# Low halves of the dense weights moved from GpSimd to VectorE in a hybrid decoder layer

### What is the reference?

```python
# x, mem (1, 256, 1024) float32; D_MODEL 1024, 4 heads, 32 experts, top 4
h = rms_norm(x, norm_mix)
z = h @ w_in                                   # 1024 -> 5120
u_pool, u_lru, u_gelu, g_a, g_b = split(z)     # 1024 columns each
y_a = pool_mixer(u_pool, w_pool_group, pool_scale) @ w_pool_proj   # means over 2, 4, 8, 16 tokens
xr = causal_depthwise_conv(u_lru, conv_w, conv_b)                  # width 4
hr = rg_lru(xr, ...)                           # two sigmoid gates per head, decay, linear scan in time
y_b = (hr * gelu(u_gelu)) @ w_lru_proj
x = x + (sigmoid(g_a) * y_a + sigmoid(g_b) * y_b) @ w_mix_out
x = x + cross_attention(rms_norm(x, norm_xattn), rms_norm(mem, norm_mem), w_q, w_kv, w_o)
x = x + moe(rms_norm(x, norm_moe), ...)        # softmax router, top 4 of 32 clamped SwiGLU experts
out = rms_norm(x, norm_final)
```

### Which lines change?

The loop over the chunks leaves GpSimd's program. VectorE gets a helper that forms all low halves up to a named chunk, in order, each as one subtraction over 2048 columns, and calls to it stand at fixed places between its other steps. What a call waits for is the high half of its chunk. The low half of the merged activations (`m_f`) is formed in the same turn as its merge, behind the weights' low half, where it was one turn later before. The cut diff:

```diff
...
         def _(pool):
             pool.dma_start(bgu_sb[:], bgu).then_inc(S["in_bgu"], 16)
-            for m, n in enumerate(SPLIT_CHUNKS):
-                if m == 0:
-                    continue
-                if m == 1:
-                    pool.wait_ge(S["dense_lo_ready"], 1)
-                pool.wait_ge(S["dense_hi_ready"], m + 1)
-                nc.gpsimd.tensor_tensor(wlo[m % SPL][:, :], raw[:, n % RAW, :],
-                                        whi[m % SPL][:, :].bitcast(F32), ALU.subtract)\
-                    .then_inc(S["dense_lo_ready"], 1)
             pool.wait_ge(S["yb_done"], 1)
...
+            next_low = [0]
+
+            def low_weights(name, j):
+
+                last = SPLIT_CHUNKS.index(DENSE[name] + j)
+                while next_low[0] <= last:
+                    m = next_low[0]
+                    dve.wait_ge(S["dense_hi_ready"], m + 1)
+                    V.tensor_tensor(wlo[m % SPL][:, :], raw[:, SPLIT_CHUNKS[m] % RAW, :],
+                                    whi[m % SPL][:, :].bitcast(F32), ALU.subtract).then_inc(S["dense_lo_ready"], 1)
+                    next_low[0] += 1
+
             dve.wait_ge(S["in_cst"], 32)
             lam0 = col[:, COL["lru_lambda"]:COL["lru_lambda"] + KT]
             link(V.scalar_tensor_tensor(lam_mag, lam0, -1.0, lam0, ALU.mult, ALU.max))
...
                 "p (a b) -> p a b", a=2)).then_inc(S["dve_seq"], 1)
             seq[0] += 1
             normalise(0, res, xs_rows)
-            dve.wait_ge(S["dense_hi_ready"], 1)
-            V.tensor_tensor(wlo[0][:, :], raw[:, 0, :], whi[0][:, :].bitcast(F32), ALU.subtract)\
-                .then_inc(S["dense_lo_ready"], 1)
+            low_weights("lrux", 0)
             low_from_psum("xT", "h", "norm_mix")
+            low_weights("lrux", 2)
 
             dve.wait_ge(S["lam_exp"], 1)
             link(V.tensor_scalar(lam_s, lam_y, 2.0, None, ALU.add))
...
             link(V.scalar_tensor_tensor(lam_c, lam_p, -16.0, lam_z, ALU.mult, ALU.add))
             dve.sem_inc(S["lam_done"], 1)
             link(V.memset(u_lru[:, :, 0:PAD], 0.0))
-            units("lrux", 4, lambda j, b: V.tensor_copy(
-                u_lru[:, 2 * j:2 * j + 2, PAD:], two(b)).then_inc(S["freed_dve"], 1))
+            for j in range(4):
+                evacuate("lrux", j, lambda j, b: V.tensor_copy(
+                    u_lru[:, 2 * j:2 * j + 2, PAD:], two(b)).then_inc(S["freed_dve"], 1))
+                low_weights(*(("lrux", 3), ("pool", 0), ("pool", 1), ("pool", 2))[j])
             dve.wait_ge(S["freed_dve"], evacuated(UNIT["lrux"] + 3)[1])
             for tap in range(CONV):
                 shift = PAD - (CONV - 1) + tap
...
                         ins.then_inc(S["dve_seq"], 1)
                         seq[0] += 1
                 if tap < CONV - 1:
+                    low_weights(*(("pool", 3), ("gelu", 0), ("gelu", 1))[tap])
                     dve.wait_ge(S["dve_seq"], seq[0])
 
             dve.wait_ge(S["xr_done"], KT)
             dve.wait_ge(S["freed_act"], evacuated(UNIT["pool"] + 3)[1])
             end = PAD + T
             link(V.tensor_tensor(win_a[:, 0:8, 2:end], u_pool[:, 0:8, 2:end], u_pool[:, 0:8, 1:end - 1], ALU.add))
+            low_weights("gelu", 2)
             link(V.tensor_tensor(win_b[:, 2:8, 4:end], win_a[:, 2:8, 4:end], win_a[:, 2:8, 2:end - 2], ALU.add))
             link(V.tensor_tensor(win_a[:, 4:8, 8:end], win_b[:, 4:8, 8:end], win_b[:, 4:8, 4:end - 4], ALU.add))
             link(V.tensor_tensor(win_b[:, 6:8, 16:end], win_a[:, 6:8, 16:end], win_a[:, 6:8, 8:end - 8], ALU.add))
+            low_weights("gelu", 3)
             for g, w in enumerate(WINDOWS):
                 src = (win_a, win_b)[g % 2]
                 early = src[:, 2 * g:2 * g + 2, PAD:2 * PAD]
...
                 link(V.scalar_tensor_tensor(pool_f[:, 2 * g:2 * g + 2, :], src[:, 2 * g:2 * g + 2, PAD:], 1.0 / w,
                                             u_pool[:, 2 * g:2 * g + 2, PAD:], ALU.mult, ALU.subtract))
             dve.sem_inc(S["pool_done"], 1)
+            low_weights("ga", 1)
 
             dve.wait_ge(S["freed_act"], evacuated(UNIT["gelu"] + 3)[1])
             link(V.tensor_tensor(gtmp_f, gelu_f, gelu_f, ALU.mult))
             link(V.tensor_scalar(gtmp_f, gtmp_f, 0.044715, 1.0, ALU.mult, ALU.add))
             V.tensor_tensor(gtmp_f, gtmp_f, gelu_f, ALU.mult).then_inc(S["gelu_arg"], 1)
+            low_weights("ga", 2)
 
             def scaled(j, b):
                 for k in (2 * j, 2 * j + 1):
...
             link(V.tensor_tensor(r_f, a_f, a_f, ALU.mult))
             link(V.scalar_tensor_tensor(b_f, r_f, 1.0, b_f, ALU.add, ALU.mult))
             V.tensor_scalar(b_f, b_f, 0.0, None, ALU.min).then_inc(S["inner_done"], 1)
+            low_weights("ga", 3)
             dve.wait_ge(S["freed_act"], evacuated(UNIT["rx"] + 3)[1])
             dve.wait_ge(S["mult_done"], 1)
             link(V.memset(b_f[:, :, 0:1], 1.0))
             link(V.tensor_tensor(b_f, b_f, i_f, ALU.mult))
             link(V.tensor_tensor(b_f, b_f, xr_f, ALU.mult))
+            low_weights("gb", 0)
             for k in range(KT):
                 V.tensor_tensor_scan(hs_f[:, k, :], a_f[:, k, :], b_f[:, k, :], 0.0, ALU.mult, ALU.add)\
                     .then_inc(S["scan_done"], 1)
 
+            low_weights("gb", 1)
             dve.wait_ge(S["scan_done"], KT)
             link(V.tensor_tensor(hs_f, hs_f, gelu_f, ALU.mult))
             dve.wait_ge(S["gelu_sig"], 1)
             V.tensor_tensor(hs_f, hs_f, gtmp_f, ALU.mult).then_inc(S["yb_done"], 1)
+            low_weights("gb", 2)
             for j in range(4):
                 low_of(pool_f, "pool", j)
+            low_weights("pp", 2)
             for j in range(4):
                 low_of(hs_f, "lru", j)
 
             dve.wait_ge(S["freed_act"], evacuated(UNIT["ga"] + 3)[1])
-            units("pp", 4, lambda j, b: V.tensor_tensor(
-                m_f[:, 2 * j:2 * j + 2, :], siga_f[:, 2 * j:2 * j + 2, :], two(b), ALU.mult)
-                .then_inc(S["freed_dve"], 1))
+            for j in range(4):
+                evacuate("pp", j, lambda j, b: V.tensor_tensor(
+                    m_f[:, 2 * j:2 * j + 2, :], siga_f[:, 2 * j:2 * j + 2, :], two(b), ALU.mult)
+                    .then_inc(S["freed_dve"], 1))
+                if j < 3:
+                    low_weights(*(("pp", 3), ("lp", 0), ("lp", 1))[j])
             normalise(1, mem_rows, mem_rows)
+            low_weights("lp", 2)
 
             def merge(j, b):
                 t2 = sigb_f[:, 2 * j:2 * j + 2, :]
...
             dve.wait_ge(S["freed_act"], evacuated(UNIT["gb"] + 3)[1])
             for j in range(4):
                 evacuate("lp", j, merge)
-                if j:
-                    low_of(m_f, "merged", j - 1)
-            low_of(m_f, "merged", 3)
+                low_weights(*(("lp", 3), ("mix", 0), ("mix", 1), ("mix", 2))[j])
+                low_of(m_f, "merged", j)
             low_from_psum("memT", "mem", "norm_mem")
+            low_weights("ka", 1)
 
             def onto_residual(j, b):
 
                 part = res[:, j // 2, (j % 2) * BANK:(j % 2 + 1) * BANK]
                 V.tensor_tensor(part, part, b, ALU.add).then_inc(S["freed_dve"], 1)
             units("mix", 4, onto_residual)
+            low_weights("kb", 0)
             normalise(2, res, xn_rows)
+            low_weights("kb", 1)
             units("ka", 2, copied(k_f))
+            low_weights("q", 0)
             low_from_psum("x1T", "xn", "norm_xattn")
-            units("kb", 2, copied(k_f[:, KT // 2:, :]))
-            units("q", 4, copied(q_f))
+            for j in range(2):
+                evacuate("kb", j, copied(k_f[:, KT // 2:, :]))
+                low_weights("q", 1 + j)
+            for j in range(4):
+                evacuate("q", j, copied(q_f))
+                low_weights(*(("q", 3), ("v", 0), ("v", 1), ("v", 2))[j])
 
...
+            low_weights("o", 1)
             for j in (1, 3):
...
             low_from_psum("oT", "attn", None)
+            low_weights("o", 3)
             units("o", 4, onto_residual)
```

### Where does the old version spend its time?

How to read it: one execution, slowest core, us unless ns; L and a number is a source line. 1 busy time by engine, 2 the same in 40 slices (tenths; PEclk the granted TensorE clock), 3 DMA queues, 4 the chain that set the end, 5 groups by cost and what they waited for, 6 DMA issues and landing times.

```text
span 1323.0 us, 18583 instructions
## 1 busy us (share of the span) xinstructions
PE 1204.0 (91%) x7545; PEld 626.3 (47%) x7545; DVE 485.9 (37%) x705; ACT 249.0 (19%) x347; POOL 238.5 (18%) x73
## 2 busy tenths in 40 slices
PE   6996999999969999998899999988999999989996
PEld 6996999998733333333333333333333333333332
DVE  6995976313223322232222222322222223222224
ACT  5427644535320100001000000000000000000002
POOL 5843786976230000000000000000000000000000
PEclk9997989999868999999999999999999999999999
DMA  7533453644968999999999999999999999999991
GB/s 283 188 123 141 146 220 135 220 171 147 350 247 356 429 428 428 429 428 429 429 428 429 428 429 429 429 428 429 429 428 428 429 428 429 428 428 429 429 428 79
DMA packets 36527, 461.25 MB, mean 349 GB/s; under 512 B 4224, under 2 KB 4240, under 8 KB 5392
## 3 DMA queue, kind: packets, MB, share of 16 engines
q1 hardware_dynamic: 36000, 459.82, 83.7%
q0 software_dynamic: 208, 0.54, 0.1%
q10 hardware_dynamic: 288, 0.45, 0.1%
HBM read 459.74 MB, written 1.05 MB: 348 GB/s over the span
## 4 chain that ended last, share of the span: by engine, by line
DMA 51%; PE 41%; DVE 4%; ACT 1%; issue 1%; SPq 0%; DVEq 0%; ACTq 0%
DMA late<-in_w_gate_up 50%; PE ps L1181 17%; PE ps L1064 4%; PE ps L1065 4%; PE ps L1066 4%; PE ps L1083 2%; PE ps L1085 2%; PE ps L1084 2%; PE ps L1099 2%; DVE act_lo L689 1%; PE ps L1232 1%; DVE s L781 1%; PE ps L1206 1%; DMA raw<-in_dense 1%; PE ps L1240 1%
## 5 line engine op out<-in xcount | busy, mean ns | idle before, releaser
L1181 PE MATMUL ps<-late,s 128*64 128x512 f32 x1128 | 517.0, 601 | 65.9 <-DMA late<-in_w_gate_up 64.9
L1182 PE MATMUL ps<-late,s 128*64 128x512 f32 x1128 | 517.0, 601 | 0.0
L1181 PEld LDWEIGHTS ps<-late,s 128*64 128x64 f32 x1128 | 144.0, 137 | 393.5 <-issue 256.3
L370 POOL TENSOR_TENSOR wlo<-raw,whi 128x2048 fp32r<-128x2048 f32 x47 | 225.6, 4812 | 116.1 <-ACT whi L449 116.1
L959 DVE TENSOR_TENSOR res<-res,ps 128x1024 f32<-128x1024 f32 x66 | 80.6, 1221 | 266.7 <-PE ps L1232 266.6
L1064 PE MATMUL ps<-act_hi,whi 128*128 128x256 f32 x576 | 165.5, 287 | 6.8 <-issue 4.6
L1065 PE MATMUL ps<-act_lo,whi 128*128 128x256 f32 x576 | 164.9, 286 | 0.0
L1066 PE MATMUL ps<-act_hi,wlo 128*128 128x256 f32 x576 | 164.7, 286 | 0.0
L1182 PEld LDWEIGHTS ps<-late,s 128*64 128x64 f32 x1128 | 144.0, 137 | 0.0
L598 ACT ACTIVATE s<-ps 128x512 f32<-128x512 f32 x64 | 34.7, 594 | 574.6 <-PE ps L1182 574.6
L1181 PE MATMUL ps<-raw,s 128*64 128x512 f32 x272 | 123.9, 598 | 0.0
(11 more groups left out here) (176 smaller groups left out, 1116.0 us busy)
## 6 DMA issues: line engine op xcount, KB each, us to landing
late<-in_w_gate_up SPq DMA_DIRECT2D x125, 2048.0 KB, 25.5
raw<-in_w_down SPq DMA_DIRECT2D x32, 2048.0 KB, 25.6
raw<-in_dense SPq DMA_DIRECT2D x51, 1024.0 KB, 4.8
late<-in_w_down SPq DMA_DIRECT2D x16, 2048.0 KB, 25.3
s<-in_w_down SPq DMA_DIRECT2D x16, 2048.0 KB, 25.3
raw<-in_w_gate_up SPq DMA_DIRECT2D x2, 2048.0 KB, 8.2
s<-in_w_gate_up SPq DMA_DIRECT2D x1, 2048.0 KB, 13.5
res<-in_x SPq DMA_DIRECT2D x2, 512.0 KB, 5.1
```

Of the source, the lines that this page charges most:

```text
L370: nc.gpsimd.tensor_tensor(wlo[m % SPL][:, :], raw[:, n % RAW, :], whi[m % SPL][:, :].bitcast(F32), ALU.subtract)\
L1181: nc.tensor.matmul(ps[0:SLOTS, bank, :], x_tile, lower, start=start, stop=stop)
L1182: return nc.tensor.matmul(ps[SLOTS:P, bank, :], x_tile, upper, start=start, stop=stop)
```

### What were the times without the change?

| | before |
|---|---|
| time, median of 3 runs | 1324.38 us (1324.0 to 1324.81) |
| profiled execution: its time, span | 1324.83 us, 1323.0 us |
| TensorE (PE) busy | 1204.0 us, 91% |
| VectorE (DVE) busy | 485.9 us, 37% |
| ScalarE (ACT) busy | 249.0 us, 19% |
| GpSimd (POOL) busy | 238.5 us, 18% |
| low halves on GpSimd, L370 | 47, 225.6 us, 4812 ns each |
| low half on VectorE, L703 | 1, 2.3 us |
| chain that ended last | DMA 51%, PE 41%, DVE 4% |

### Faster or slower?

The kernel needs nearly the same time, 0.48% less.

The changed kernel takes 1318.85 us (median of 5 runs, 1316.53 to 1319.99) against 1324.81 us (median of 5, 1324.0 to 1325.34): ratio 0.9952, 95% interval 0.9941 to 0.9963, 6.0 us faster. 1316.4 us with a range of 1312.5 to 1320.0 us had been forecast: the time is inside the range, 2.45 us above the forecast.

A forecast was written before the change was run, and what follows sets the result against it. TensorE was taken as the limit most of the time, at 5.76 us per unit of 48 matmuls. Removing its 8.0 us of losses gave 1324.4 - 8.0 = 1316.4 us, range 1312.5 to 1320.0 us.

The forecast's parts named there:

- The cause: Gate A to pooling projection: GpSimd's subtractions stretch VectorE's SBUF operations, eight scans to 13.5 us, delaying TensorE.
- The size of the stretch's gain: Between gate A and pooling projection, TensorE's losses go: 3.62, 1.00 and 0.91 us idle, 2.5 us half clock; 8.0 us.
- the work before 125 us: TensorE's waits near 98 and 103 to 112 us follow weight loads and stay; earlier, the convolution shortens.
- The 8.0 us reach the end: After 178 us TensorE was never idle until 350 us, so the whole 8.0 us is carried to the end.
- VectorE's chain: From 133.6 us: 17.3 us of its own plus three or four low halves; pooling operand ready near 158 to 160 us.
- The slower side: VectorE's long operations are slow by themselves; low halves add about four times 2.29 us, giving 1333.5 us; chance of slower 0.04.

### Why was the prediction right, but for one step?

The prediction said that GpSimd's subtractions stretch VectorE's operations in SBUF; that in the stretch from gate A to the pooling projection this costs TensorE 8.0 us; that VectorE can take over all subtractions behind TensorE's 5.76 us units; and that the 8.0 us reach the end.

- **The cause was right and is shown.** The prediction said that GpSimd's subtractions stretch VectorE's operations, and that this reaches TensorE between gate A and the pooling projection. The kernel became 6.0 us faster (1324.8 to 1318.85 us) because there VectorE and GpSimd no longer hold each other up on the chain that feeds TensorE. VectorE's product ahead of the scans took 6.62 us before and 2.29 us after, the eight scans 13.5 and 4.8 us, four low halves of 512 columns 15.6 and 2.5 us. With all low halves left on VectorE and GpSimd made busy again, on constants and a tile that nobody reads, the product took 5.5 us, the scans 8.0 us, and the kernel 1334.4 us against 1318.6 us.

  Before, the two timelines show the hold itself, GpSimd's first and VectorE's second:

```profile
137.28 4.95 POOL L370 TENSOR_TENSOR wlo<-raw,whi 128x2048 fp32r<-128x2048 f32 x1 [1.71 <-ACT whi L449]
```

```profile
137.76 6.62 DVE L779 TENSOR_TENSOR s<-s 128x2048 f32<-128x2048 f32 x1
```

  GpSimd's operation ends at 142.23 us. VectorE's starts 0.5 us behind GpSimd's start and ends at 144.38 us, 2.15 us behind GpSimd's end, about its own 2.29 us. The Trainium skill (SBUF — State Buffer, "Who interferes with whom") says that a VectorE instruction with two SBUF inputs contends with a GpSimd instruction that reads SBUF, and that the one issued first holds the shared ports for its whole instruction. By that rule a product of 2.29 us that comes second takes what is left of the other and then its own time; the trace agrees, with 6.62 us before and 5.51 us in the run with GpSimd made busy, where GpSimd's operation ended at 139.73 us and the product again 2.15 us behind it.

  TensorE stopped twice before, and the two stops had different last links. The second, 0.91 us up to 177.59 us, waited for VectorE's low halves of the pooling operand. The first and longer one ended as the low half of gate B's last chunk was ready, and that was GpSimd's own work, as its timeline and TensorE's show:

```profile
160.39 6.50 POOL L370 TENSOR_TENSOR wlo<-raw,whi 128x2048 fp32r<-128x2048 f32 x1 [6.56 <-ACT whi L449]
```

```profile
167.00 0.55 PE L1064 MATMUL ps<-act_hi,whi 128*128 128x256 f32 x1 [4.62 <-issue]
```

  This subtraction started late, since ScalarE's high half stood in its program behind a wait for the eight scans, until 157.91 us; and it took 6.50 us, not the 4.62 us of one with VectorE idle beside it (at 184.2 us), since it began 0.15 us behind a product of VectorE's; it ended 4.36 us behind that product's end.

- **The size of the stretch's gain was right.** 8.0 us were summed from TensorE's idle time, 5.5 us, and from its time at half clock, 2.5 us. Between the ends of the stretch the traces give 8.24 us. The kernel before with only the eight halves of this stretch moved to VectorE took 1316.2 us against 1324.8 us, 8.6 us less. So the work before 125 us had no part in it, as said. In the changed kernel the convolution ended 19 us earlier (63.4 against 82.1 us), and TensorE's longest wait behind the per-head products was 9.3 us before and 9.2 us after: what it waited for goes back to weight loads, which the chain has with 4.95 and 4.83 us there.

- **"The 8.0 us reach the end" failed.** The prediction carried all of the gain to the end, on the ground that VectorE can take over all subtractions behind TensorE. It rested on VectorE's load, 2.29 of each 5.76 us, and on TensorE's never being idle after 178 us before. In the changed kernel's loop that merges the two branches VectorE's turn became 6.78 us: two steps of the merge, a wait of 2.6 us for the high half which ScalarE makes only behind the merged activations of the same turn, the low half of 2.29 us, and the low half of the activations. It fell behind TensorE by a microsecond a turn, and the last PSUM bank was emptied late. The low halves themselves came in time; what came late was a bank, because an evacuation stood in program order behind a wait for somebody else. TensorE idled for 2.44 us. From the two medians of the kernel before, 1324.4 and 1324.8 us, - 8.2 + 2.4 gives 1318.6 to 1319.0 us, and the changed kernel's medians are 1318.85 and 1318.6 us. With the low halves formed one turn later in this loop the wait was gone, and the kernel took 1314.7 us; 1.5 us of these 3.9 us are more than the wait, of the size that TensorE's clock makes between executions (1.6 and 2.0 us in two places), and not shown to come from the edit.

- **VectorE's chain was sized well.** The pooling operand had been put at 158 to 160 us, and it was ready at 154.2 us: 2.5 us of that since the stretch began earlier in that execution, and most of the rest since scans and low halves took 0.8 us less than summed; three weight halves stood ahead of them, the lower of the two counts. There was slack either way, so this moved nothing.

- **The slower side did not come.** The rival for a slower kernel said that VectorE's long operations are slow by themselves, for 1333.5 us. Its own durations without GpSimd, 0.67 us for a scan of 256 columns and 2.29 us for a product of 2048, show that they are not.

What stays open: how much of the 8 us is due to the holding and how much to a half that takes 2.3 us on VectorE and 4.8 us on GpSimd, since no run has the halves on GpSimd without the holding. An estimate from the rows before gives it all to the holding: without the wait for stretched scans ScalarE's high half would have been ready near 153.4 us (150.86 us in the changed kernel, whose stretch began 2.5 us earlier), GpSimd would have been done with its three halves before that near 152.2 us (4.62 us behind the last one's high half at 147.5 us), and its next 4.62 us end near 158.0 us, ahead of TensorE's stop at 162.4 us. It is also open how often the clock falls behind the 2.4 us wait and at the start of the experts, and where the 1.5 us come from.

### What carries over to other kernels?

- Where GpSimd and VectorE both work on SBUF, look in VectorE's timeline for one form with two durations. The difference, summed along the chain that feeds the bottleneck, is an upper bound of what moving GpSimd's work gives; the slack ahead of the bottleneck comes off it. Here the chain from the first product to the pooling operand's low halves became 21.4 us shorter, and TensorE gained 8.2 us. So 4.8 us of GpSimd were worth replacing by 2.3 us of VectorE, though VectorE was the busier one, and eight moved halves of 47 gave 8.6 us, where all 47 as placed gave 6.0 us.
- When work is put by hand into an engine's program, count a turn of each loop with its waits, not its busy time, and look at what stands behind each new wait: an evacuation behind a wait for a third engine holds a PSUM bank. Do first what releases others, and put the step that has to wait one turn later.

### What did the runs show that was not expected?

- VectorE's smallest operations were held as long as its largest. Before, a product of 8 columns lasted 4.3 us, and after the same took 0.17 us (timelines of VectorE before and after):

```profile
21.99 4.30 DVE L710 TENSOR_TENSOR router<-router 128x8 f32<-128x8 f32 x1
```

```profile
22.00 0.17 DVE L711 TENSOR_TENSOR router<-router 128x8 f32<-128x8 f32 x1
```

- The hold goes both ways. In the run with GpSimd made busy, its operation of 1536 columns took 4.1 us at 127.8 us, and 5.3 us on average in the three from 134.8 us, between VectorE's products and scans; before, the half that TensorE waited for took 6.50 us on GpSimd instead of 4.62 us.
- An idle time of TensorE can cost more than its length, and not in each execution: behind the same 2.4 us the granted clock averaged 0.74 over 6 us in one execution and 1.00 in another, 1.6 us of difference. The scatter was larger ahead of gate A: four executions of kernels with the changed program up to gate A's first evacuation reached it between 124.66 and 127.39 us, which is why the stretch was measured between two milestones and not from the start.
